# Memory read-outs and second-norm chunks turned by DMA transposes on SyncE's queue instead of by TensorE

## The edit

The read-outs and the second-norm chunks of 128 positions are no longer products of TensorE. SyncE issues one crossbar DMA transpose of 128 x 1024 bf16 for each, 16 for the read-outs (into `hmT`, two buffers) and 16 for the second norm (straight into `hT`). VectorE then multiplies the read-out from SBUF in one operation for a chunk, and applies gain and shift to `hT` in place, in eight operations for a pair of chunks. The halo of 4 positions still goes through TensorE. The pairs of the second norm are formed anew, and SyncE's list takes the transposes in the order of the schedule.

```diff
...
-          "h2": [[[0, 1], [2, 3], [4, 5], [6, 7], [8]], [[0, 1], [2, 3], [4, 5], [6, 7]]]}
+          "h2": [[[0], [1, 2], [3, 4], [5, 6], [7, 8]], [[0, 1], [2, 3], [4, 5], [6, 7]]]}
...
-        late = max(m + 15.0, gates_done + 3.0 + 2.0 * c)
-        mem += [(m, ("S", c)), (m + 1.0, ("K", c)), (m + 4.0, ("X", c, 0)), (m + 4.01, ("X", c, 1)), (m + 7.0, ("P", c, 0)), (m + 8.0, ("P", c, 1)),
-                (late, ("D", c, 0)), (late + 1.0, ("D", c, 1))]
+        mem += [(m, ("S", c)), (m + 1.0, ("K", c)), (m + 4.0, ("X", c, 0)), (m + 4.01, ("X", c, 1)), (m + 7.0, ("P", c, 0)), (m + 8.0, ("P", c, 1))]
+        if CHUNKS[st][c][1] < 128:
+            mem.append((max(m + 15.0, gates_done + 3.0), ("D", c)))
...
+    sp = [(when["ada", n] + 1.0, ("bada", n + 1 if n == 4 else 10)) for n in (4, 5)] if st == 0 else []
...
         x = when["X", c, 1]
+        late = max(x + 13.0, when["o", 7, nb - 1] + 3.0 + 1.5 * c)
+        if CHUNKS[st][c][1] == 128:
+            dve.append((late, ("D", c)))
+            sp.append((x + 8.0, ("T", c)))
...
+OUT_PE = [[("out", 0), ("out", 1), ("out", 2), ("halo", 0)] + [("out", c) for c in range(3, 9)], [("out", c) for c in range(8)]]
+OUT_DVE = [[("out", 0), ("xn", 0), ("out", 1), ("out", 2), ("xn", 1), ("halo", 0), ("out", 3), ("xn", 2), ("out", 4), ("xn", 3), ("gain", 1), ("out", 5), ("xn", 4),
+            ("out", 6), ("xn", 5), ("gain", 2), ("out", 7), ("xn", 6), ("out", 8), ("xn", 7), ("gain", 3), ("xn", 8)],
+           [("out", 0), ("out", 1), ("xn", 0), ("out", 2), ("xn", 1), ("out", 3), ("xn", 2), ("gain", 0), ("out", 4), ("xn", 3), ("out", 5), ("xn", 4),
+            ("gain", 1), ("out", 6), ("xn", 5), ("out", 7), ("xn", 6), ("gain", 2), ("xn", 7)]]
+
+UPSEQ = [[("a", 0, 0), ("a", 1, 0), ("gain", g, 0), ("g", 0, 0), ("g", 1, 0), ("a", 0, 1), ("a", 1, 1), ("g", 0, 1), ("a", 2, 2), ("g", 1, 1)]
+         + [u for j in range(3, NFF) for u in (("a", j, 2), ("g", j - 1, 2))] + [("g", NFF - 1, 2)] for g in (4, 3)]
...
+    K.hmT = [K.xt[1].bitcast(BF16)[:, i * D:(i + 1) * D].rearrange("p (k t) -> p k t", t=128) for i in range(2)]
...
+def turned(T, K, st, c):
+
+    return T.at(f"h2T{K.xnb_of['h2', st, c]}", st, c)
+
+
+def xnb_free(T, K, name):
+
+    kind, st, c = name
+    whole = kind in ("hm", "h2") and CHUNKS[st][c][1] == 128
+    if kind == "hm":
+        return T.at(f"hT{c % 2}", st, c) if whole else T.at("psum", "D", st, c)
+    if kind == "h2":
+        return turned(T, K, st, c) if whole else T.at("psum", "tr", "h2", st, 0)
+    return T.at("psum", *read_by_pe(name))
...
-    def mem_D(st, c, half):
+    def mem_D(st, c):
         t0, p, _ = CHUNKS[st][c]
         hm = K.xnb[K.xnb_of["hm", st, c]]
-        b, olds = P.take(("D", st, c, half), "dve_out")
+        b, olds = P.take(("D", st, c), "dve_out")
         freed(olds)
         ev = T.at("hm", st, c)
         if T.new("pe", ev):
             pe.wait_ge(*ev)
-        for kk in range(4):
-            k = half * 4 + kk
-            ins = pe.matmul(psum[:, b, kk * 128:kk * 128 + p], lhsT=hm[0:p, k * 128:(k + 1) * 128], rhs=K.identb[0:p, 0:p], start=True, stop=True)
-        ins.then_inc(*T.up("psum", "D", st, c, half))
+        for k in range(8):
+            ins = pe.matmul(psum[:, b, k * p:(k + 1) * p], lhsT=hm[0:p, k * 128:(k + 1) * 128], rhs=K.identb[0:p, 0:p], start=True, stop=True)
+        ins.then_inc(*T.up("psum", "D", st, c))
...
-    def h2_group(st, g):
-        transp(("h2", st, g), [(K.xnb[K.xnb_of["h2", st, c]], T.at("xn", "h2", st, c), CHUNKS[st][c][1]) for c in GROUPS["h2"][st][g]])
+    def h2_halo():
+        b, olds = P.take(("tr", "h2", 0), "h2halo")
+        freed(olds)
+        ev = T.at("xn", "h2", 0, 0)
+        if T.new("pe", ev):
+            pe.wait_ge(*ev)
+        xn = K.xnb[K.xnb_of["h2", 0, 0]]
+        for k in range(8):
+            ins = pe.matmul(psum[:, b, k * HAL:(k + 1) * HAL], lhsT=xn[0:HAL, k * 128:(k + 1) * 128], rhs=K.identb[0:HAL, 0:HAL], start=True, stop=True)
+        ins.then_inc(*T.up("psum", "tr", "h2", 0, 0))
...
+    def h2_gain(st, g):
         c0, n = group_cols("h2", st, g)
-        transp(("h2", st, g), K.hT, c0, n, K.G2, SH2)
+        need(*(turned(T, K, st, c) for c in GROUPS["h2"][st][g]))
+        for k in range(8):
+            hk = K.hT[:, k, c0:c0 + n]
+            dve.tensor_scalar(out=hk, in0=hk, scalar1=K.G2[:, k:k + 1], scalar2=modc[:, SH2 + k:SH2 + k + 1], op0=ALU.mult, op1=ALU.add).then_inc(
+                *T.up("dve_out", "tr", "h2", st, g, k))
+
+    def h2_halo():
+        over = lambda v: v.rearrange("p (k o) -> p k o", o=1).to_broadcast([128, 8, HAL])
+        t0 = CHUNKS[0][0][0]
+        dve.tensor_tensor(out=K.halo, in0=psum[:, P.of(("tr", "h2", 0)), 0:8 * HAL].rearrange("p (k t) -> p k t", t=HAL), in1=over(K.G2[:]), op=ALU.mult)._wait_ge(
+            *T.at("psum", "tr", "h2", 0, 0)).then_inc(*T.up("h2halo", "tr", "h2", 0))
+        dve.tensor_tensor(out=K.hT[:, :, t0:t0 + HAL], in0=K.halo, in1=over(modc[:, SH2:SH2 + 8]), op=ALU.add)._wait_ge(*T.at("h2halo", "tr", "h2", 0)).then_inc(*T.up("h2halo"))
...
-        sgo = K.sgoT[:, half * 4:half * 4 + 4, t0:t0 + p]
-        dve.tensor_tensor(out=sgo, in0=psum[:, P.of(("D", st, c, half)), :].rearrange("p (k t) -> p k t", k=4)[:, :, 0:p], in1=sgo, op=ALU.mult)._wait_ge(
-            *T.at("psum", "D", st, c, half)).then_inc(*T.up("dve_out", "D", st, c, half))
+        sgo = K.sgoT[:, :, t0:t0 + p]
+        if p < 128:
+            turned, landed = psum[:, P.of(("D", st, c)), 0:8 * p].rearrange("p (k t) -> p k t", k=8), T.at("psum", "D", st, c)
+        else:
+            turned, landed = K.hmT[c % 2], T.at(f"hT{c % 2}", st, c)
+        dve.tensor_tensor(out=sgo, in0=turned, in1=sgo, op=ALU.mult)._wait_ge(*landed).then_inc(*T.up("dve_out", "D", st, c))
...
+    def turn_hm(st, c):
+
+        if CHUNKS[st][c - 2][1] == 128 and c >= 2:
+            sp.wait_ge(*T.at("dve_out", "D", st, c - 2))
+        elif st == 1 and c < 2:
+            sp.wait_ge(*T.at("xn", "f", 1, (7, 6)[c]))
+        sp.wait_ge(*T.at("hm", st, c))
+        sp.dma_start_transpose(out=K.hmT[c % 2], in_=K.xnb[K.xnb_of["hm", st, c]][:, 0:D]).then_inc(*T.up(f"hT{c % 2}", st, c, n=16))
+
+    def turn_h2(st, c):
+        i = K.xnb_of["h2", st, c]
+        if c == 1 - st:
+            sp.wait_ge(*T.at("psum", "gm", st, 7, len(TBS[st]) - 1))
+        t0 = CHUNKS[st][c][0]
+        sp.wait_ge(*T.at("xn", "h2", st, c))
+        sp.dma_start_transpose(out=K.hT[:, :, t0:t0 + 128], in_=K.xnb[i][:, 0:D]).then_inc(*T.up(f"h2T{i}", st, c, n=16))
...
-            for n, before in ((4, None), (5, 4), (10, 5), (11, 10)):
-                bada(n, before)
-        for c in range(NCH[st]):
+            bada(4, None)
+            load_residual(0, 0)
+        for kind, n in MIX[st][3]:
+            if kind == "T":
+                turn_hm(st, n)
+            else:
+                bada(n, {5: 4, 10: 5}[n])
+        if st == 0:
+            bada(11, 10)
+        for c in range(1 - st, NCH[st]):
             load_residual(st, c)
+        for c in range(1 - st, NCH[st]):
+            turn_h2(st, c)
...
```

More of the change, by code:

```diff
@@ L111, in mix_orders @@
         m = max(first + c * period, at["v", c, 1] + 3.0)
-        late = max(m + 15.0, gates_done + 3.0 + 2.0 * c)
-        mem += [(m, ("S", c)), (m + 1.0, ("K", c)), (m + 4.0, ("X", c, 0)), (m + 4.01, ("X", c, 1)), (m + 7.0, ("P", c, 0)), (m + 8.0, ("P", c, 1)),
-                (late, ("D", c, 0)), (late + 1.0, ("D", c, 1))]
+        mem += [(m, ("S", c)), (m + 1.0, ("K", c)), (m + 4.0, ("X", c, 0)), (m + 4.01, ("X", c, 1)), (m + 7.0, ("P", c, 0)), (m + 8.0, ("P", c, 1))]
+        if CHUNKS[st][c][1] < 128:
+            mem.append((max(m + 15.0, gates_done + 3.0), ("D", c)))
     pe = [x for _, x in sorted(fill + mem, key=lambda e: e[0])]
-    us = {"S": 0.3, "K": 0.3, "X": 0.45, "P": 0.25, "D": 0.25, "v": 1.71, "G5": 0.1, "ada": 2.0}
+    us = {"S": 0.3, "K": 0.3, "X": 0.45, "P": 0.25, "D": 0.3, "v": 1.71, "G5": 0.1, "ada": 2.0}
     when, t = {}, 0.0
@@ L133, in mix_orders @@
     order = lambda v: [x for _, x in sorted(v, key=lambda e: e[0])]
-    return pe, order(act), order(dve)
+    return pe, order(act), order(dve), order(sp)
 MIX = [mix_orders(0), mix_orders(1)]
@@ L154 @@
 PASSES = [[(0, None), (1, 0), (2, 1), (3, 2), (4, 3)], [(5, 4), (6, 5), (7, 6), (0, 7)]]
[L156 to L160, removed]
[3 rows of a table removed]
-UPSEQ = [[("tr", g, 0) for g in gs[:-1]] + [("a", 0, 0), ("a", 1, 0), ("tr", gs[-1], 0), ("g", 0, 0), ("g", 1, 0), ("a", 0, 1), ("a", 1, 1), ("g", 0, 1), ("a", 2, 2), ("g", 1, 1)]
-         + [u for j in range(3, NFF) for u in (("a", j, 2), ("g", j - 1, 2))] + [("g", NFF - 1, 2)] for gs in ((3, 4), (3,))]
+OUT_PE = [[("out", 0), ("out", 1), ("out", 2), ("halo", 0)] + [("out", c) for c in range(3, 9)], [("out", c) for c in range(8)]]
[5 more added lines that the diff above has]
+         + [u for j in range(3, NFF) for u in (("a", j, 2), ("g", j - 1, 2))] + [("g", NFF - 1, 2)] for g in (4, 3)]
```

(71 more changed lines are left out.)

## What the kernel has to compute

```python
def mixer(h, ...):
    proj = h @ w_in + b_in
    xin, bg, cg, q, k, v, o, ig, fg, gate_c, gate_m = jnp.split(proj, _split_points(), axis=-1)
    y_conv = bg * causal_dwconv(cg * xin, conv_mix_w)
    p_conv = y_conv @ w_proj_conv
    hm = mlstm_chunkwise(to_heads(q), to_heads(k), to_heads(v), ig, fg)   # chunks of 128, 4 heads of 256
    hm = rmsnorm(hm, mlstm_head_g)                                        # per head
    hm = jax.nn.sigmoid(o).reshape(B, S, H, MLSTM_DV) * hm
    p_mlstm = hm.reshape(B, S, MLSTM_DIM) @ w_proj_mlstm
    z = jax.nn.sigmoid(gate_c) * p_conv + jax.nn.sigmoid(gate_m) * p_mlstm
    return z @ w_out

def conv_ffn(h, w_up, conv_ffn_w, w_down):
    a, gt = jnp.split(h @ w_up, 2, axis=-1)                               # 2 x 2816
    return (jax.nn.silu(causal_dwconv(a, conv_ffn_w)) * gt) @ w_down

def reference(...):
    sh1, sc1, gt1, sh2, sc2, gt2 = jnp.split((silu(c) @ w_ada + b_ada)[:, None, :], 6, axis=-1)
    h = rmsnorm(x, g_norm_mix) * (1.0 + sc1) + sh1
    x = x + gt1 * mixer(h, ...)
    h = rmsnorm(x, g_norm_ffn) * (1.0 + sc2) + sh2
    x = x + gt2 * conv_ffn(h, w_up, conv_ffn_w, w_down)
    return rmsnorm(x, g_final)
```

## Where the time went without the edit

| | before |
|---|---|
| median time, us | 1298.36 |
| profiled execution: slowest core's span, us | 1296.8 |
| all cores' spans, us | 1292.6 to 1296.8 |
| TensorE matmul busy | 1245.9 us, 96% |
| VectorE busy | 695.3 us, 54% |
| ScalarE busy | 568.7 us, 44% |
| GpSimd's DMA queue, share of 16 engines | 48.0% |
| SyncE's DMA queue, share of 16 engines | 5.6% |
| TensorE's part of the chain that ended last | 88% |

### Its profile

How to read it: one execution, slowest core, us unless ns; L and a number is a source line. 1 busy time by engine, 2 the same in 40 slices (tenths; PEclk the granted TensorE clock), 3 DMA queues, 4 the chain that set the end, 5 groups by cost and what they waited for, 6 DMA issues and landing times.

```text
span 1296.8 us, 20324 instructions; the slowest of 8 cores (1292.6 to 1296.8 us)
## 1 busy us (share of the span) xinstructions
PE 1245.9 (96%) x7678; PEld 684.0 (53%) x7678; DVE 695.3 (54%) x1353; ACT 568.7 (44%) x1088; POOL 109.6 (8%) x148
## 2 busy tenths in 40 slices
PE   2999999999999999999999999999999999999998
PEld 1545655667666646666644444455444444444443
DVE  2783244877423466666754334677433475556534
ACT  2764457565222255554533336755212265444112
POOL 6261000000000000000000000000000000000000
PEclk9989999999999999999999999999999999999999
DMA  9995405585987364433457652533825573314602
GB/s 162 182 209 91 66 1 84 88 127 84 189 154 117 66 131 78 85 61 70 76 137 158 141 92 45 86 66 68 160 42 89 105 122 65 68 33 77 103 16 114
DMA packets 35158, 126.65 MB, mean 98 GB/s; under 512 B 2804, under 2 KB 3060, under 8 KB 35064
## 3 DMA queue, kind: packets, MB, share of 16 engines
q0 software_dynamic: 28144, 101.61, 48.0%
q1 hardware_dynamic: 6920, 23.73, 5.6%
HBM read 214.34 MB, written 8.39 MB: 172 GB/s over the span
## 4 chain that ended last, share of the span: by engine, by line
PE 88%; DVE 4%; DMA 3%; ACT 3%; issue 1%; POOL 0%; ACTq 0%; DVEq 0%; POOLq 0%
PE psum L558 50%; PE psum L891 12%; PE psum L811 8%; PE psum L862 5%; PE psum L712 4%; DMA arena<-xin 2%; PE psum L584 2%; PE psum L679 1%; PE psum L541 1%; DMA wslot<-w_ada 1%; DVE arena L1453 1%; PE psum L752 1%; PE psum L753 1%; PE psum L522 1%; ACT sqj L1085 0%
## 5 line engine op out<-in xcount | busy, mean ns | idle before, releaser
L558 PE MATMUL psum<-arena,wslot 128*128 128x512 bf16 (+1 forms) x4000 | 718.6, 337 | 7.1 <-ACT arena L988 4.2
L558 PEld LDWEIGHTS psum<-arena,wslot 128*128 128x128 bf16 x4000 | 388.0, 98 | 305.1 <-issue 13.2
L1014 ACT ACTIVATE arena<-psum,pcol_t 128x512 bf16<-128x512 f32 (+2 forms) x180 | 105.8, 601 | 221.4 <-PE psum L558 219.8
L891 PE MATMUL psum<-wslot,arena 128*128 128x512 bf16 x704 | 152.7, 379 | 1.2 <-ACT arena L988 1.2
L811 PE MATMUL psum<-arena,wslot 128*128 128x512 bf16 (+1 forms) x640 | 116.3, 336 | 0.0
L971 ACT ACTIVATE sqj<-arena 128x1024 bf16<-128x1024 f32 (+3 forms) x50 | 52.7, 1054 | 138.1 <-DVE arena L1696 99.5
L891 PEld LDWEIGHTS psum<-wslot,arena 128*128 128x128 bf16 x704 | 68.7, 98 | 83.9 <-issue 1.7
L1165 ACT ACTIVATE arena<-arena 128x1028 f32<-128x1028 f32 (+3 forms) x48 | 47.5, 989 | 117.4 <-DVE arena L1663 117.4
L811 PEld LDWEIGHTS psum<-arena,wslot 128*128 128x128 bf16 x640 | 62.4, 97 | 48.7
L1661 DVE SCALAR_TENSOR_TENSOR arena<-arena,pcol_t 128x1028 f32<-128x1028 f32 (+3 forms) x48 | 57.5, 1198 | 41.9 <-ACT arena L1164 41.9
L1014 ACT ACTIVATE arena<-psum 128x512 f32<-128x512 f32 (+1 forms) x110 | 53.7, 506 | 26.3 <-PE psum L558 26.3
(11 more groups left out here) (204 smaller groups left out, 1185.0 us busy)
## 6 DMA issues: line engine op xcount, KB each, us to landing
wslot<-w_in POOLq DMA_DIRECT2D x32, 1024.0 KB, 12.7
wslot<-w_ada POOLq DMA_DIRECT2D x12, 1024.0 KB, 15.0
wslot<-w_up_a POOLq DMA_DIRECT2D x10, 1024.0 KB, 11.3
wslot<-w_up_g POOLq DMA_DIRECT2D x10, 1024.0 KB, 14.8
arena<-xin SPq DMA_DIRECT2D x16, 512.0 KB, 15.4
wslot<-w_down POOLq DMA_DIRECT2D x8, 1024.0 KB, 10.3
y<-arena SPq DMA_DIRECT2D x16, 512.0 KB, 2.7
xt<-xin SPq DMA_DIRECT2D x10, 512.0 KB, 4.6
```

Of the source, the lines that this page charges most:

```text
L558: ins = pe.matmul(psum[:, b, 0:n], lhsT=w[:, k, col0:col0 + 128], rhs=K.hT[:, k, t0:t0 + n], start=(k == 0), stop=(k == 7))
L891: ins = pe.matmul(psum[:, b, :], lhsT=K.act[jj][:, t0:t0 + 128], rhs=w[:, jj % 8, :], start=(jj == 0), stop=(jj == NFF - 1))
L1014: act.activation(out=out[:, t0:t0 + n], in_=psum[:, P.of(name + (i,)), 0:n], func=func, **kw)._wait_ge(*T.at("psum", *name, i)).then_inc(* ...
```

## Forecast, written ahead of the run

It took TensorE, busy for 96% of the span, as the bound. 20 us of work removed + 3 of waits - 2 in the mixer - 4 of new stall = 17 us off 1298.4: about 1281 us, range 1274 to 1310.

## On the chip

The edit cost 6.1% of the run time.

The changed kernel takes 1378.63 us (median of 4 runs) against 1297.73 us: a ratio of 1.0607, 95% interval 1.0579 to 1.0635, so 6% slower.

What follows compares the result with a forecast made beforehand.

Steps and rivals of the forecast that it cites:

- The landing, estimated at 4 us: Each of 32 added 256 KB crossbar transfers lands in 4 us, between a 512 KB store and queued 512 KB loads.
- In the mixer it is free: Read-outs come some 15 us apart, their products far later: free but for about 2 us where the first ones bunch.
- 2 us of new stall before each up projection: Last chunk's rows have roughly 4 us until the waiting product, then VectorE's gain follows; 2 us charged to each stage.
- 20 us of TensorE's work removed: Turning products leave TensorE: 11.9 us for read-outs and 8.5 us for line 541, counted as 20 us for both.
- 3 us of waits: Waits before line 541 (2.2 us) and the first up projection (1.77 us), with the second stage's like, counted cautiously.
- the 11.9 us counted: Removing 128 turning products of read-outs from TensorE was to save 11.9 us.
- the 8.5 us counted as gain: Removing 128 of line 541's 224 products: 10.4 us by share, counted as 8.5 us from their time in the trace.
- The way in which it could end slower: Transfers hold the queue 7.7 us, chunks come every 3.5 us: 34 us lateness per stage before up projection, near 1328 us.

Runs made afterwards that it cites:

- light weights: Changed kernel and the one before, every weight load after the eighth bringing an eighth of its columns: 1288.0 and 1288.7 us against 1292.9 to 1295.9 us.

## Looking back

### Why the prediction was wrong

The main cause: a crossbar transpose of one chunk lands in 3 us when the transfer engines are free, and in up to 21 us (slowest core; 26 us on another) when weight loads are under way. Its first packet then starts 4 to 5 us after issue, and its 1024 small packets pass one for one with the loads' packets, some 42 a microsecond instead of 1000, until the loads end. The loads run beside the very places where the chunks are turned. VectorE, which works a fixed list, stands at the late chunks for 84 us, and TensorE behind it. With the weight loads cut to an eighth, all transposes landed within 6.4 us on every core, and the changed kernel took 1288 us against 1295 us for the kernel before with the same cut. With full loads it took 1379 against 1298 us.

The Trainium skill's "DMA: Bandwidth & Descriptors", section "Queues, rings and completion order", says that each transfer engine goes round the queues that have work, a packet at a time. The trace's counts agree: in one microsecond there were 47 pieces of 256 B of the transpose and 48 of 4096 B of the weights, and with the weights cut into pieces of 1024 B it was 151 and 147. Whether an engine changes queues after each piece or after several of them, these counts do not show.

- **The landing, estimated at 4 us, between a store at 2.7 us and queued loads at 15.4 us.** This step failed. Both bounds were transfers of big packets, and the estimate was one figure for all places. A transpose had no one landing: 3.0 us alone, 6.7 and 7.0 us in the median of the two kinds, 21.1 us at the most.
- **"In the mixer it is free", at a cost of 2 us where the first read-outs bunch.** Wrong, and the biggest miss. The first mixer lost 29 us on the mid core (the median of the 8 cores), 24 us of them as more idle time of TensorE; on the slowest core VectorE waited 45.8 us for read-outs in both mixers. The products that need a read-out are far later, as the prediction said; but VectorE's multiplication of it stood only some 13 us after the product that makes the read-out in that engine's list, ahead of evictions that TensorE needed at once. With that multiplication moved to 28 us, the first mixer took 175.5 us instead of 206.1, though landings still reached 26 us.
- **2 us of new stall before each up projection.** Too small even without contention: with light weights the up projections still took 5.3 and 3.5 us longer than with TensorE's turning, the longest wait being 7.6 us, for VectorE's gain stands behind the taps of two blocks in its list. With full weights they took 12.7 and 16.5 us longer. The up projection's own weights are loaded just there (sent from 485 to 527 us), as the merge and the output projection give up their buffers.
- **20 us of TensorE's work removed, and 3 us of waits.** The direction held; the size was too big. With light weights the two mixers became 3.8 and 5.2 us shorter and the two output projections 3.5 and 1.8 us, 14 us together, of which the up projections gave back 9. So even with light weights only the read-outs paid: 9.0 us less in the mixers, for the 11.9 us counted, while the second norm's half lost 3.5 us, for the 8.5 us counted as gain.
- **The way in which it could end slower: each transfer holds the queue for 7.7 us, and eight pile up before the up projection, near 1328 us.** Right in where, not in how. The chunks did land late before the up projection, and with the second norm's chunks alone by crossbar the kernel took 1328.6 us. That the number is met is chance, for 1328 was meant for the whole change. And a transfer did not hold its queue for a fixed time: with the weight loads cut to an eighth each landed within 6.4 us, 3.1 us in the median. The step also left out the mixer: the read-outs alone by crossbar cost 3.6%, more than the norms' 2.3%. It was also given a chance of 0.20 only, while the trace had no transpose to go by.
- **No step counted TensorE's clock.** After the first stall the slowest core's granted clock stood at 0.79 to 0.81 from 241 to 445 us, where the kernel before had 0.98 and more. On this core and its neighbour the first merge took 126 us for 116, though TensorE was idle there for 1.1 us at most. The clock is not the whole of the merge's loss: on four other cores it took 121 to 132 us with 5 to 16 us of idle time, and on two it took 116 and 117 us as before.

What stays open: why the clock of two cores stayed at 0.81 long after the stalls and the others' didn't. It is a part of the slowest core's time and not all of it: the two ended at 1379.0 and 1366.2 us, and a core without it at 1368.6 us. Nor is it wholly settled why cutting the weights into packets of a quarter, which made the longest landing 10 us shorter and the mid core's first mixer 13 us, left the kernel at 1374 to 1378 us; VectorE's waits fell only from 84 to 74 us, and the later stages gave back most of the gain. Also, in one long landing the weight load nearly stood from 293 to 297 us (3 to 7 packets in a microsecond instead of 42), while the transpose went on at 32 to 52 packets, each of which took 325 to 410 ns instead of 31; turns alone don't tell that. With VectorE's multiplication moved later, such a stretch held a weight load until TensorE had to wait 9.2 us for it; what brings it about no run shows.

### What to carry to other kernels

A transfer of many small packets, a transpose above all, has no landing time of its own: count its packets, and the packets a microsecond of whatever else uses the transfer engines at that moment, and ask when those loads end. Before work is moved from a busy engine to a transfer, ask which engine will stand at its landing and what lies behind in that engine's list; a use placed late enough made landings of 26 us nearly harmless in the mid core's mixers. Where the result is needed within a few microseconds, as before the up projection, and loads run beside it, TensorE's 1 us of turning for two chunks is the cheaper way.

### What the runs showed of the hardware

Sixteen turning products of TensorE cost 1.06 us for 512 KB. One crossbar transpose of 256 KB took 3.04 us from issue to landing when alone: 1.2 us to its first packet, 1.4 us of packets. In a row with others the packets ran at up to 1021 of 256 B in a microsecond, 261 GB/s. The Trainium skill's "DMA: Bandwidth & Descriptors", section "Latency and other measured facts", has 261 GB/s, measured on one kernel, for a transpose whose middle dimension is not contiguous; the second-norm chunks, which are written into a slice of `hT`, reached it here in the busiest microsecond. The rate was never the trouble. While loads were queued, the first packet came 4 to 5 us after issue.

In the median the transposes did not slow the weight loads: an input projection's weights land in 12.2 us after and 12.7 before. SyncE's own loads of x, which share the transposes' queue, take 19.5 us for 15.4.

```profile
wslot<-w_in POOLq DMA_DIRECT2D x32, 1024.0 KB, 12.2
```

In this kernel the stalls cost clock as well as time. On the changed kernel's slowest core (windows: stretch; its length and busy us by engine with counts, TensorE's first; then granted clock, share of the transfer engines, GB/s):

```profile
225.00:241.00 16.00, 14.15 (x107) 9.38 (x107) 5.54 (x18) 6.69 (x18) 0.04 (x1) 1.00 0.76 134
241.00:305.00 64.00, 44.05 (x258) 26.95 (x260) 30.96 (x71) 23.30 (x57) 2.85 (x4) 0.79 0.67 87
305.00:369.00 64.00, 63.24 (x417) 40.47 (x423) 40.81 (x91) 31.46 (x74) 3.57 (x5) 0.79 0.56 91
369.00:445.00 76.00, 75.25 (x472) 46.63 (x479) 20.48 (x42) 13.10 (x24) 6.42 (x9) 0.81 0.83 152
445.00:495.00 50.00, 49.68 (x342) 33.48 (x346) 20.41 (x35) 11.46 (x21) 2.14 (x3) 1.00 0.34 56
```

TensorE was busy for 44 of 64 us in the stretch of the stalls, and its clock fell from the 2.4 GHz level to 0.79 of it on average; the trace's clock record has the 1.2 GHz level three times from 246 to 311 us, for 28 us in all. It stayed at 0.79 to 0.81, between the two levels, for 140 us in which TensorE was busy nearly all the time, and came back to 1.00 after that.
